# Router products split around the transpositions, ranks before gates, and gathered rows rounded in two halves

## What was changed

The router products of the first half of the columns, first block of tokens, are issued ahead of the last transpositions. VectorE scales the rows of block 0 (`h_tok`) ahead of the logits and those of block 1 behind the chosen experts. Ranks and picks come ahead of the copy of the counts and of the gates, and `rt_rank` is signalled twice. The rounding of gathered rows is made in two halves of the columns, for job 0 and for every later job; TensorE waits for a half of `xs_lo` ahead of the slab that reads it.

```diff
+            def router_products(c, b):
+                pe.wait_ge(ht_done, 2 * c + 2)
+                for k in range(4 * c, 4 * c + 4):
+                    ins = nc.tensor.matmul(acc[:, b, 0:NE], h_t[:, k, b * P:b * P + P], router[:, k, :],
+                                           start=k == 0, stop=k == KC - 1)
+                return ins
+
+            pe.wait_ge(router_scaled, 1)
+            router_products(0, 0)
             x_transposes(TR_H, 1, 6)
-            pe.wait_ge(router_scaled, 1)
-            for c in range(2):
-                pe.wait_ge(ht_done, 2 * c + 2)
-                for b in range(NB):
-                    for k in range(4 * c, 4 * c + 4):
-                        ins = nc.tensor.matmul(acc[:, b, 0:NE], h_t[:, k, b * P:b * P + P], router[:, k, :],
-                                               start=k == 0, stop=k == KC - 1)
+            router_products(0, 1)
+            for b in range(NB):
+                ins = router_products(1, b)
             ins.then_inc(rt_mm, 1)
...
-            nc.tensor.matmul(acc[:, 2, 8:8 + NE], before[:, :], chosen[:, 1, :], start=False, stop=True, skip_group_check=True)
+            nc.tensor.matmul(acc[:, 2, 8:8 + NE], before[:, :], chosen[:, 1, :], start=False, stop=True, skip_group_check=True).then_inc(rt_rank, 1)
...
-                ins.then_inc(gather_mm, 1)
+                    if k % 4 == 3:
+                        ins.then_inc(gather_mm, 1)
...
             def job_products(job, further=False):
                 j = job.j
                 col = slice(0, 512)
-                pe.wait_ge(xs_lo_done, j + 1)
-
                 def chunk(c, first, i=0):
                     jc = j * FE_CHUNKS + (i * 3 + c)
                     pe.wait_ge(e_silu, jc + 1)
                     for q in range(2):
+                        if first:
+                            pe.wait_ge(xs_lo_done, j * 2 + (q + 1))
...
             def gather_out(job):
-                act.wait_ge(gather_mm, job + 1)
-                nc.scalar.copy(xs_hi[:, :, :], tb[:, 0:2, :].rearrange("p i (k t) -> p (i k) t", t=P)).then_inc(xs_hi_done, 1)
+                for i in range(2):
+                    act.wait_ge(gather_mm, job * 2 + (i + 1))
+                    nc.scalar.copy(xs_hi[:, 4 * i:4 * i + 4, :], tb[:, i, :].rearrange("p (k t) -> p k t", t=P)).then_inc(xs_hi_done, 1)
...
+            def h_rows(b):
+                V.scalar_tensor_tensor(h_tok[:, b, :], x[:, b, :], rr[:, b:b + 1], gain_row[:, :], ALU.mult, ALU.mult).then_inc(h_done, 1)
+
+            h_rows(0)
             dve.wait_ge(rt_mm, 1)
...
             V.tensor_tensor(chosen[:, :, :], hot1[:, :, :], hot2[:, :, :], ALU.add).then_inc(rt_rank_in, 1)
+            h_rows(1)
+            not_chosen = slot_f[:, 3, :, :]
+            dve.wait_ge(rt_rank_in, 1)
+            step(V.tensor_scalar(not_chosen, chosen[:, :, :], -1000.0, 1000.0, ALU.mult, ALU.add))
+            settle()
+            dve.wait_ge(rt_rank, 1)
+            step(V.tensor_tensor(rank[:, :, :], acc[:, 2, 0:2 * NE].rearrange("p (b e) -> p b e", b=NB), not_chosen, ALU.add))
+            settle()
             for b in range(NB):
-                ins = V.scalar_tensor_tensor(h_tok[:, b, :], x[:, b, :], rr[:, b:b + 1], gain_row[:, :], ALU.mult, ALU.mult)
-            ins.then_inc(h_done, 1)
+                ins = V.tensor_scalar(pick[:, b, :], iota[:, :], rank[:, b, 0:1], None, ALU.is_equal)
+            ins.then_inc(pick_done, 1)
+            dve.wait_ge(rt_rank, 2)
+            V.tensor_copy(over[:, 7, :], acc[:, 3, 0:NE]).then_inc(rt_counts, 1)
+
+            def gather_out(job):
+                for i in range(2):
+                    dve.wait_ge(xs_hi_done, job * 2 + (i + 1))
+                    k4 = slice(4 * i, 4 * i + 4)
+                    V.tensor_tensor(xs_lo[:, k4, :], tb[:, i, :].rearrange("p (k t) -> p k t", t=P), xs_hi[:, k4, :].bitcast(f32), ALU.subtract).then_inc(xs_lo_done, 1)
+
+            gather_out(0)
             dve.wait_ge(rt_e, 1)
```

More of the change, by code:

```diff
@@ L467, in job_loads @@
                 sp.wait_ge(x_sent, 16 * 2 * NB)
-                sp.wait_ge(gather_mm, job.j + 1)
+                sp.wait_ge(gather_mm, job.j * 2 + 2)
                 sp.dma_start(x_slot[:, :], x_slots[bass.ds((job.j + 1) * P, P), :]).then_inc(x_slot_in, 16)
@@ L789, in gather_first @@
                 pe.wait_ge(pick_done, 1)
-                pe.wait_ge(h_done, 1)
+                pe.wait_ge(h_done, 2)
                 for k in range(KC):
@@ L1278, in _ @@
                     step(G.tensor_copy(slot_of[:, 2 * b + i:2 * b + i + 1], job[:, b, :]))
-            pool.wait_ge(h_done, 1)
+            pool.wait_ge(h_done, 2)
             pool.wait_ge(slots_cleared, 32)
@@ L1610, in _ @@
             settle()
[L1611 to L1627, removed]
             def e_mult(job, c, i=0):
```

## What the kernel has to compute

```python
def moe_ffn(x, norm_g, w_router, w_gate, w_up, w_down):
    h = rmsnorm(x, norm_g).reshape(-1, D_MODEL)
    logits = (h @ w_router).astype(jnp.float32)
    top_val, top_idx = lax.top_k(logits, TOP_K)
    gates = jax.nn.softmax(top_val, axis=-1)
    combine = jnp.sum(jax.nn.one_hot(top_idx, N_EXPERTS, dtype=jnp.float32)
                      * gates[..., None], axis=1)
    y = jnp.zeros(h.shape, jnp.float32)
    for e in range(N_EXPERTS):
        y = y + combine[:, e:e + 1] * swiglu(h, w_gate[e], w_up[e], w_down[e]).astype(jnp.float32)
    return y.astype(x.dtype).reshape(x.shape)
# ...
        if l % 2 == 0:
            e = l // 2
            x = x + swiglu(rmsnorm(x, ffn_norm[l]), ffn_w_gate[e], ffn_w_up[e], ffn_w_down[e])
        else:
            e = l // 2
            x = x + moe_ffn(x, ffn_norm[l], moe_router[e], moe_w_gate[e], moe_w_up[e],
                            moe_w_down[e])
```

## The kernel as it stood

| what | value |
|---|---|
| median of three runs | 1663.74 us (1659.64 to 1665.05) |
| profiled execution, its time | 1660.71 us |
| its span | 1658.8 us |
| TensorE busy | 1594.3 us, 96% of the span |
| VectorE busy | 1243.1 us, 75% |
| ScalarE busy | 1083.7 us, 65% |
| reciprocal of the norm ends (VectorE) | 663.86 us into the span |
| three products of the ranks (TensorE) | 668.07 to 669.52 us |
| first expert product (TensorE) | 680.76 us |

### Its profile

The page is one execution under the profiler, slowest core; times in us unless marked ns, Lnnn a source line. Parts: engine busy times, 40 slices in busy tenths (PEclk is TensorE's granted clock), DMA queues, the critical chain, the costliest instruction groups (busy, mean ns, idle before and its releaser), DMA issues.

```text
span 1658.8 us, 20567 instructions
## 1 busy us (share of the span) xinstructions
PE 1594.3 (96%) x7664; PEld 1327.9 (80%) x7664; DVE 1243.1 (75%) x1063; ACT 1083.7 (65%) x1005; POOL 39.4 (2%) x79
## 2 busy tenths in 40 slices
PE   7989999999899989899999999999999999999995
PEld 5879999778678867778888888888888888888884
DVE  5995446476457554589789898888898997997995
ACT  5555444455556555577777877877777877777773
POOL 0000000000000000610000000000000000000000
PEclk9999999999999999799999999999999999999998
DMA  7105565545465532499999999999999999999996
GB/s 304 66 1 167 177 211 212 203 175 209 171 235 200 194 109 95 168 395 391 374 364 387 379 388 376 368 391 365 369 398 380 364 390 364 373 387 367 383 378 228
DMA packets 67478, 475.05 MB, mean 286 GB/s; under 512 B 5475, under 2 KB 5987, under 8 KB 15844
## 3 DMA queue, kind: packets, MB, share of 16 engines
q1 hardware_dynamic: 63362, 465.23, 73.8%
q10 hardware_dynamic: 2914, 4.96, 0.8%
q0 software_dynamic: 1152, 4.19, 0.7%
HBM read 467.03 MB, written 15.73 MB: 291 GB/s over the span
## 4 chain that ended last, share of the span: by engine, by line
PE 83%; DVE 8%; ACT 3%; DMA 3%; issue 2%; ACTq 0%; POOLq 0%; POOL 0%; SPq 0%; DVEq 0%
PE acc L816 17%; PE acc L811 16%; PE acc L812 16%; PE acc L505 9%; PE acc L510 9%; PE acc L506 9%; PE tb L494 4%; DVE sb_conv_t L1398 4%; DVE sb_w_lo L1311 2%; ACT sb_w_hi L878 2%; DMA sb_raw<-in_gate_up 1%; PE acc L719 1%; PE tb L743 1%; DMA sb_raw<-in_down 1%; PE tb L745 1%
## 5 line engine op out<-in xcount | busy, mean ns | idle before, releaser
L1311 DVE TENSOR_TENSOR sb_w_lo<-sb_raw,sb_w_hi 128x2048 fp32r<-128x2048 f32 (+2 forms) x434 | 957.5, 2233 | 280.1 <-ACT sb_w_hi L878 279.2
L878 ACT CAST sb_w_hi<-sb_raw 128x2048 fp32r<-128x2048 f32 (+2 forms) x434 | 801.0, 1867 | 298.7 <-PE acc L510 118.6
L811 PE MATMUL acc<-sb_w_hi,sb_xs_hi 128*128 128x512 f32 x896 | 355.7, 397 | 3.7 <-DVE sb_xs_lo L1625 2.5
L812 PE MATMUL acc<-sb_w_hi,sb_xs_lo 128*128 128x512 f32 x896 | 350.2, 391 | 0.0
L505 PE MATMUL acc<-sb_w_hi,sb_xt_hi 128*128 128x512 f32 (+1 forms) x672 | 246.2, 368 | 1.4 <-DVE sb_xt_lo L1349 1.1
L506 PE MATMUL acc<-sb_w_hi,sb_xt_lo 128*128 128x512 f32 (+1 forms) x672 | 243.7, 364 | 0.0
L816 PE MATMUL acc<-sb_w_lo,sb_xs_hi 128*128 128x512 f32 x896 | 241.5, 391 | 1.7 <-DVE sb_w_lo L1311 1.7
L811 PEld LDWEIGHTS acc<-sb_w_hi,sb_xs_hi 128*128 128x128 f32 x896 | 168.8, 188 | 41.1 <-ACT sb_w_hi L878 4.5
L816 PEld LDWEIGHTS acc<-sb_w_lo,sb_xs_hi 128*128 128x128 f32 x896 | 166.9, 188 | 41.5 <-DVE sb_w_lo L1311 6.9
L812 PEld LDWEIGHTS acc<-sb_w_hi,sb_xs_lo 128*128 128x128 f32 x896 | 169.0, 189 | 33.9
L811 PE MATMUL acc<-sb_w_hi,sb_aet_hi 128*128 128x512 f32 x448 | 175.1, 391 | 0.0
(11 more groups left out here) (204 smaller groups left out, 1114.5 us busy)
## 6 DMA issues: line engine op xcount, KB each, us to landing
sb_raw<-in_gate_up SPq DMA_DIRECT2D x113, 2048.0 KB, 9.7
sb_raw<-in_down SPq DMA_DIRECT2D x56, 2048.0 KB, 9.8
sb_raw<-in_fixed SPq DMA_DIRECT2D x31, 2048.0 KB, 7.6
sb_raw<-in_fixed SPq DMA_DIRECT2D x16, 1376.0 KB, 6.0
sb_bias_t<-in_bias SPq DMA_DIRECT2D x16, 384.0 KB, 3.6
sb_x_slot<-x_slots SPq DMA_DIRECT2D x8, 512.0 KB, 10.5
y_slots<-sb_y_e ACTq DMA_DIRECT2D x8, 512.0 KB, 8.1
sb_raw<-in_fixed SPq DMA_DIRECT2D x2, 1024.0 KB, 8.5
```

The costliest lines, as they stand in the source:

```text
L811: nc.tensor.matmul(o, xh[:, k0 + kk, :], wh[:, kk, col], start=first and kk == 0, stop=False)
L812: nc.tensor.matmul(o, xl[:, k0 + kk, :], wh[:, kk, col], start=False, stop=False)
L878: nc.scalar.copy(w_hi[:, slab.ring, 0:n], raw[:, slab.raw, 0:n]).then_inc(hi_done, 1)
L1311: V.tensor_tensor(w_lo[:, slab.ring, 0:n], raw[:, slab.raw, 0:n], w_hi[:, slab.ring, 0:n].bitcast(f32), ALU.subtract).then_inc(lo_done, 1)
```

## Forecast, written ahead of the run

TensorE was taken to bound the kernel where the experts run, busy in 96% of the span. Gains of 2.5 (earlier gather) + 2.5 (rounding) + 1.0 (clock) = 6.0 us gave 1657.7 us, between 1654 and 1661.5.

## Timing with the edit

New time over old: 0.9963, so close to no change.

| | kernel before | changed kernel |
|---|---|---|
| median of 20 runs | 1663.55 us | 1657.79 us |
| lowest to highest | 1659.64 to 1667.39 us | 1652.38 to 1660.71 us |
| profiled execution: time, span | 1660.71, 1658.8 us | 1658.06, 1656.2 us |

The ratio of the times, after to before, is 0.9963 with a 95% interval of 0.9955 to 0.9972: faster by 4.7 to 7.5 us.

The account below looks back on a forecast made before the run.

Parts of the forecast that it names:

- Router: Ahead of the logits: a quarter of the router products fits into idle TensorE time, so logits start earlier; gain 0.9 us.
- Picks: Chosen experts to gather: picks about 3.1 us after in place of 3.95; gather 2.5 us earlier, router gain included.
- Rounding: Behind the gather: the first half is rounded while the second is gathered, so TensorE's 2.55 us wait all but goes; 2.5 us.
- Clock: First expert slab: without the idle, TensorE's granted clock should not fall again; saves at most 1.6 us, counted as 1.0.
- Given back: ScalarE's chain and the loads that gate the first job move forward about as much, so little is given back.
- The other side: Split roundings cost each of eight jobs about 1 us on ScalarE and VectorE, clock stays low: 1669 us; slower 0.04.

## Afterwards

### Why the prediction held, and where its terms were off

The change made the kernel faster because TensorE gets to the experts sooner and runs their first slab at the full clock: counted from the last residual addition, the last step ahead of the change, the second slab of expert weights starts 7.27 us earlier (26.07 us behind the addition before, 18.80 after), and what follows takes as long as it did, within 0.7 us. The median went from 1663.55 to 1657.79 us, and 1657.7 was predicted. The 7.27 us are 2.60 (the gather starts earlier), 0.43 (it runs faster), 2.79 (no wait for the rounding behind it) and 1.45 (the first slab runs at the full clock). The forecast summed 2.5 + 2.5 + 1.0 = 6.0 us for the same path. It had the places of the gain right, but the terms for the rounding and the clock were too small, the faster gather was missing, and one reason was too simple. That the time came within 0.1 us of the forecast is partly luck: the interval of the measured gain, 4.7 to 7.5 us, is far wider than that, and the path in the trace moved by 1.27 us more than the sum.

- **Router.** The forecast was that the logits start 0.9 us earlier, because a quarter of the router products moves into idle time, and half of the row scaling then bounds them. They start 0.98 us earlier, and no idle is left in front of them. The forecast's own terms give 0.98 too (666.08 against 663.86 + 1.24 = 665.10 us), which it wrote as 0.9.
- **Picks.** The gather was put 2.5 us earlier and starts 2.60 earlier. From the end of the step that forms the chosen experts to the gather the forecast allowed 2.4 us, 3.1 less the 0.7 of the gate steps; it is 2.36 us (671.02 to 673.38), where it was 3.96. The one row scaling left in that stretch is hidden as forecast: VectorE waits 0.33 us for the third rank product behind it. The split router products and the earlier picks were not run apart, so their shares, 0.98 and 1.62 us, are read from the trace alone.
- **Rounding.** 2.5 us were forecast for the wait of 2.55 us behind the gather. 2.79 went: the first product now starts as the last products of the gather drain. With the halved rounding as the only change the distance from the addition to the second slab fell from 26.07 to 21.86 us, and the kernel ran in 0.9983 of the time (0.9973 to 0.9994), 1.0 to 4.5 us faster. The Trainium skill's page "Perfetto Trace Analysis", section "Optimizing Scalar/DVE Operations", says that where ScalarE or VectorE have room but cause bubbles on other engines, broken-up instructions may let work be done sooner, and that every instruction has an overhead of its own. The traces agree with both: two halves took 0.59 us each on ScalarE where one piece took 1.01, and the wait of 2.55 us went.
- **Clock, mis-sized.** The forecast counted 1.0 us, on the ground that without the idle the clock would not fall a second time. The first slab went from 4.27 to 2.82 us, so 1.45. The gather took 5.80 us in place of 6.23, a gain of 0.43 that the sum left out: the clock rose 4.2 us behind its start (673.38 to 677.5) and not 5.0 (671.98 to 677.0). The forecast had read a granted clock of 0.75 over the gather; that was the mean of 674 to 680 us, and over the gather itself the clock was at 0.50 until 677.0.
- **Clock, the reason too simple.** With unused products put into the idle of the kernel before, the clock stayed up and the first slab took 2.84 us (one execution). So with the old order of work the clock falls only if TensorE idles there. But the idle is not enough: with the order of work changed and the rounding left in one piece, the same 2.55 us of idle stood there and the clock stayed at 1.00, in two of two executions, while the kernel before let it fall in two of two. The rows show one difference ahead of the idle. In the kernel before, TensorE had worked for 1.2 us since the clock's rise when the idle began (677.0 to 678.2), and the clock fell 2.2 us into the idle, at 680.4. With the order changed it had worked for 1.6 us since the rise (679.1 to 680.7, and the same in the other execution). Whether this decides between the two cases was not tested. The Trainium skill's page "TensorE: Matmul & The Clock Gate", section "What's actually happening", has the clock follow TensorE's recent activity, at 1.2 or 2.4 GHz. The traces agree so far as the clock stands at 0.50 or 1.00 wherever it does not change within a window, and its fall hung on more than the length of the last gap.
- **One saving, not two.** The 1.45 us belong to neither part alone, since either part wins them. Counted to the second slab, the changed order without the halves saved 4.41 us, the halves without the changed order 4.21, and both 7.27, which is 1.35 less than the sum of the two.
- **Given back.** Little was expected, since ScalarE's chain moves forward too. Counted from the addition, the table load ahead of its first weight rounding moved by only 3.45 us (20.32 to 16.87), as it stands behind the second half of the rounding, but the first gate activation moved by 7.15 (30.35 to 23.20). From the second slab to the end of the span the kernel before took 973.8 and 974.3 us in two executions, the changed kernel 974.4, and the changed kernel with halves in its first job only 974.2. In the two main traces the end of the span moved 6.60 us, 0.67 less than the second slab. That is within the scatter: two executions of the kernel with the order changed alone took 972.8 and 974.7 us over the same part. So no loss is shown, and one below a microsecond isn't excluded.
- **The other side.** The way to a slower kernel was that the halves cost each of eight jobs 1 us and the clock stays low. With halves in the first job only the ratio to the kernel before was 0.9962, against 0.9963 with halves everywhere, and the clock rose earlier than before.

The trace's 7.27 us and the 5.76 us between the medians don't contradict each other: the interval of the ratio goes from 4.7 to 7.5 us. What blurs the time is at least in part code ahead of the change. The same kernel before reached the last residual addition at 658.96 us in one execution and at 664.04 in another.

### What to carry to other kernels

Where an engine waits for the whole of a buffer that its next instruction reads only in part, signal and convert in parts that match the order of reading: the first part is converted under the production of the second. Gains on two sides of a pause in TensorE need not add up: here the clock's fall behind the pause was paid once, and either change alone saved it, so that together they won 1.35 us less than the sum. Measure each alone and both together. To judge a change of some microseconds in a long kernel, count from the last event in front of the change, since here the unchanged part alone varied by 5 us.

### What the runs showed that was not expected

The same idle of 2.55 us let the clock fall to 0.50 in one order of work and left it at 1.00 in the other, each time in two of two executions. Ahead of the idle TensorE had worked for 1.2 us at the upper level in the first case and for 1.6 us in the second. The clock's rise during the gather also moved by more than the gather did. Read from windows of 1 us, it came 18.1 us behind the last residual addition in the kernel before (677.0 and 682.1) and 14.6 us behind it in the changed kernel (677.5): 3.5 us earlier, where the gather starts 2.6 earlier. With the order changed alone it was 14.7 us in both executions. These places were the same to about 0.1 us within each kernel, although its two executions reached the addition 5.1 us apart (the kernel before) and 5.6 us apart (the order changed alone). Why the clock rises where it does is left open.
